# A hybrid transformer block's mixer: VectorE takes both decay multiplies, and the gated norm is spread over units

## What was changed

VectorE takes the multiply of both directions' `e_in` by `g_mask`, in an event "ssd_w" of its own at the head of the next unit, ahead of that unit's scores and maximum (and behind the scaling of the probabilities of the unit before). GpSimd no longer multiplies `e_in`; its multiply of `e_cum` is cut in two halves with a signal each. ScalarE makes the backward half of `e_cum` after the two exponentials, not before them. TensorE's matmuls of a chunk go by pairs of heads, and wait for each term where it is used. The second score buffer comes into use only after the last chunk's ssd_y. In the gated norm gs and gi are popped at one place of a unit, gz and gr at a later one, so that a step and the next lie in different units. The counts of the semaphores that are left follow.

```diff
--- before.py
+++ after.py
@@ -78,7 +78,7 @@
     ws_ready=1, trA=TR_A, trA_out=TR_A, trB=TR_B, trB_out=TR_B, xw_ready=STEPS, st_pe=STEPS, st_ready=STEPS,
     pm_pe=2, pm_out=2, s_ready=UNITS, max_ready=UNITS, exp_ready=UNITS, p_ready=UNITS, pv_pe=UNITS,
     pv_out=2 * ATT_HEADS, g_pe=TT, cb_pe=2 * TT, gm_ready=2 * TT, d_ready=TT, d_back_ready=TT, ecum_ready=2 * TT,
-    e_ready=2 * TT, w_ready=TT, w_back_ready=TT, cdec_ready=TT, xdt_ready=2 * TT, y_pe=TT, y_out=2 * TT, gz_ready=2,
+    e_ready=2 * TT, w_ready=2 * TT, cdec_ready=2 * TT, xdt_ready=2 * TT, y_pe=TT, y_out=2 * TT, gz_ready=2,
     gsq_ready=2, gss_pe=2, groot_ready=1, ginv_ready=1, m_early=2, m_hi_ready=KC, m_lo_ready=KC,
 )
 
@@ -331,7 +331,7 @@
         d_ready, d_back_ready = sem("d_ready"), sem("d_back_ready")
         ecum_ready = sem("ecum_ready")
         e_ready = sem("e_ready")
-        w_ready, w_back_ready = sem("w_ready"), sem("w_back_ready")
+        w_ready = sem("w_ready")
         cdec_ready = sem("cdec_ready")
         c_both_landed = sem("c_both_landed")
         xdt_ready = sem("xdt_ready")
@@ -486,8 +486,10 @@
             todo = list(chunks)
             last_c, two_buffers = None, None
             for u in range(len(units) + 3):
+                if last_c is not None:
+                    ev.append(("ssd_w", last_c, u))
                 if u < len(units):
-                    if two_buffers is None and not states and not todo:
+                    if two_buffers is None and not states and not todo and last_c is None:
                         two_buffers = u
                     ev.append(("S", u, units[u]))
                 if 2 <= u < len(units) + 2:
@@ -500,7 +502,7 @@
                 if last_c is not None:
                     ev.append(("ssd_y", last_c))
                     last_c = None
-                if gate_now and gates and gates[0][0] != "gi":
+                if gate_now and gates and gates[0][0] in ("gs", "gi"):
                     ev.append(gates.pop(0))
                 if todo and not states:
                     last_c = todo.pop(0)
@@ -508,9 +510,9 @@
                 for _ in range(2):
                     if states:
                         ev.append(states.pop(0))
-                if gate_now and gates:
+                if gate_now and gates and gates[0][0] in ("gz", "gr"):
                     ev.append(gates.pop(0))
-                elif gate_now and early and (early[0][1] < 4 or u >= 3 and units[min(u, len(units) + 2) - 3][0] > early[0][1] - 4):
+                elif gate_now and not gates and early and (early[0][1] < 4 or u >= 3 and units[min(u, len(units) + 2) - 3][0] > early[0][1] - 4):
                     ev.append(early.pop(0))
                 if u < len(units) and units[u][1] == 1 and units[u][0] + 1 < ATT_HEADS:
                     ev.append(("tr", "q", units[u][0] + 1))
@@ -788,15 +790,11 @@
                                                dts[:, cc, 4 * d:4 * d + 4].unsqueeze(2).to_broadcast([P, HEADS, HD_SSD]), ALU.mult)\
                                 .then_inc(xdt_ready, 1)
                         pool.wait_ge(ecum_ready, l * INCS["ecum_ready"] + 2 * n_y + 2)
-                        v = e_cum[:, :, :].rearrange("p (g r) s -> p g r s", r=2)
-                        pool.tensor_tensor(v, v, c_both[:, :, cc * P:(cc + 1) * P].unsqueeze(2).to_broadcast([P, 2, 2, P]), ALU.mult)\
-                            .then_inc(cdec_ready, 1)
-
-                        pool.wait_ge(e_ready, l * INCS["e_ready"] + 2 * n_y + 2)
-                        pool.wait_ge(gm_ready, l * INCS["gm_ready"] + 2 * n_y + 2)
-                        v = e_in[:, 1, :, :].rearrange("p (g r) s -> p g r s", r=2)
-                        pool.tensor_tensor(v, v, g_mask[:, 1, :, :].unsqueeze(2).to_broadcast([P, 2, 2, P]), ALU.mult)\
-                            .then_inc(w_back_ready, 1)
+                        for g in range(2):
+                            v = e_cum[:, 2 * g:2 * g + 2, :]
+                            pool.tensor_tensor(v, v, c_both[:, g, cc * P:(cc + 1) * P].unsqueeze(1).to_broadcast([P, 2, P]), ALU.mult)\
+                                .then_inc(cdec_ready, 1)
+
                         n_y += 1
                 sum_squares(2 * l + 1, r0)
 
@@ -1096,16 +1094,16 @@
                         for d in range(DIRS):
                             act.wait_ge(cb_pe, l * INCS["cb_pe"] + 2 * n_y + d + 1)
                             rows = slice(64 * d, 64 * d + 64)
+                            if d == 1:
+                                for h in range(HEADS):
+                                    ins = act.activation(e_in[:, 1, h, :], banks[:, 4, h * P:(h + 1) * P], ACT.Relu,
+                                                         bias=cs_tok[:, 1, cc, h:h + 1], scale=-1.0)
+                                ins.then_inc(d_back_ready, 1)
+                                act.wait_ge(d_ready, l * INCS["d_ready"] + n_y + 1)
+                                act.activation(e_in[:, 0, :, :], e_in[:, 0, :, :], ACT.Exp).then_inc(e_ready, 1)
+                                act.wait_ge(d_back_ready, l * INCS["d_back_ready"] + n_y + 1)
+                                act.activation(e_in[:, 1, :, :], e_in[:, 1, :, :], ACT.Exp, scale=-1.0).then_inc(e_ready, 1)
                             act.activation(e_cum[rows, :, :].rearrange("p h s -> p (h s)"), banks[rows, 5 - d, :], ACT.Exp).then_inc(ecum_ready, 1)
-
-                        for h in range(HEADS):
-                            ins = act.activation(e_in[:, 1, h, :], banks[:, 4, h * P:(h + 1) * P], ACT.Relu,
-                                                 bias=cs_tok[:, 1, cc, h:h + 1], scale=-1.0)
-                        ins.then_inc(d_back_ready, 1)
-                        act.wait_ge(d_ready, l * INCS["d_ready"] + n_y + 1)
-                        act.activation(e_in[:, 0, :, :], e_in[:, 0, :, :], ACT.Exp).then_inc(e_ready, 1)
-                        act.wait_ge(d_back_ready, l * INCS["d_back_ready"] + n_y + 1)
-                        act.activation(e_in[:, 1, :, :], e_in[:, 1, :, :], ACT.Exp, scale=-1.0).then_inc(e_ready, 1)
                         n_y += 1
                     elif e[0] == "gz":
                         act.wait_ge(gz_ready, l * INCS["gz_ready"] + e[1] + 1)
@@ -1577,7 +1575,7 @@
                         n_st += 1
                     elif e[0] == "S":
                         u, (h, t) = e[1], e[2]
-                        if u:
+                        if scaled < u - 1:
                             scale_probs(u - 1, units[u - 1][1])
                             scaled = u - 1
                         dve.wait_ge(s_ready, l * INCS["s_ready"] + u + 1)
@@ -1613,13 +1611,18 @@
                             dve.tensor_tensor(g_mask[:, d, :, :], banks[:, 6, 256:512].rearrange("p (g s) -> p g s", g=2),
                                               tri.unsqueeze(1).to_broadcast([P, 2, P]), ALU.mult).then_inc(gm_ready, 1)
                         n_y += 1
+                    elif e[0] == "ssd_w":
+                        u = e[2]
+                        if scaled < u - 1:
+                            scale_probs(u - 1, units[u - 1][1])
+                            scaled = u - 1
+                        dve.wait_ge(gm_ready, l * INCS["gm_ready"] + 2 * n_y)
+                        for d in range(DIRS):
+                            dve.wait_ge(e_ready, l * INCS["e_ready"] + 2 * n_y - 1 + d)
+                            v = e_in[:, d, :, :].rearrange("p (g r) s -> p g r s", r=2)
+                            dve.tensor_tensor(v, v, g_mask[:, d, :, :].unsqueeze(2).to_broadcast([P, 2, 2, P]), ALU.mult)\
+                                .then_inc(w_ready, 1)
                     elif e[0] == "ssd_y":
-
-                        dve.wait_ge(e_ready, l * INCS["e_ready"] + 2 * n_y - 1)
-                        dve.wait_ge(gm_ready, l * INCS["gm_ready"] + 2 * n_y)
-                        v = e_in[:, 0, :, :].rearrange("p (g r) s -> p g r s", r=2)
-                        dve.tensor_tensor(v, v, g_mask[:, 0, :, :].unsqueeze(2).to_broadcast([P, 2, 2, P]), ALU.mult)\
-                            .then_inc(w_ready, 1)
                         y_evac(e[1], n_y - 1)
                     elif e[0] == "gz":
                         dve.wait_ge(y_out, l * INCS["y_out"] + 2 * n_y)
@@ -1983,7 +1986,7 @@
                         if u == two_buffers:
 
                             pe.wait_ge(d_ready, l * INCS["d_ready"] + n_y)
-                            pe.wait_ge(d_back_ready, l * INCS["d_back_ready"] + n_y)
+                            pe.wait_ge(ecum_ready, l * INCS["ecum_ready"] + 2 * n_y)
                         elif u:
 
                             pe.wait_ge(exp_ready, l * INCS["exp_ready"] + (u if u < two_buffers else u - 1))
@@ -2042,15 +2045,20 @@
                         n_y += 1
                     elif e[0] == "ssd_y":
                         cc = e[1]
-                        pe.wait_ge(w_ready, l * INCS["w_ready"] + n_y)
```

(22 more changed lines are left out.)

## The computation

```python
# one direction; the other runs over flipped tokens
a_cs = jnp.cumsum(a, axis=-1)
Lmat = jnp.exp(segsum(a))                                  # decay inside the chunk
scores = jnp.einsum('bclhn,bcshn->bhcls', Cc, Bc) * Lmat
y_diag = jnp.einsum('bhcls,bcshp->bclhp', scores, x)
y_off = jnp.einsum('bclhn,bchpn,bhcl->bclhp', Cc, prev_states, jnp.exp(a_cs))
return (y_diag + y_off).reshape(Bsz, L, H, P), final

g = (y * jax.nn.silu(z)).reshape(Bsz, L, SSD_GROUPS, -1)   # gated_rmsnorm
g = g * lax.rsqrt(jnp.mean(g * g, axis=-1, keepdims=True) + EPS)
```

## Where the time went without the edit

| what | value |
|---|---|
| time, median of 3 runs | 1621.31 us (1619.05 to 1621.92) |
| the profiled execution's own time | 1627.24 us |
| its span | 1625.1 us, 22334 instructions |
| TensorE matmul busy | 1552.6 us, 96% |
| VectorE busy | 874.7 us, 54% |
| ScalarE busy | 590.8 us, 36% |
| GpSimd busy | 145.0 us, 9% |
| 225 to 276 us (chunks, first layer): TensorE, VectorE, ScalarE, GpSimd busy | 43.64, 31.89, 30.82, 21.16 us of 51 |
| 276 to 331 us (units and gated norm, first layer) | 50.89, 29.52, 28.15, 0.00 us of 55 |
| chain that ended last: TensorE, VectorE, ScalarE | 83%, 9%, 4% |

### One profiled run, no edit

One profiled execution on the slowest core, in us unless ns is written; L12 is line 12 of the kernel. 1 busy time (PEld: TensorE's weight loads), 2 busy tenths in 40 slices (PEclk: granted clock), 3 DMA queues, 4 the chain that ended last, 5 costly groups with the idle time before them and its releaser, 6 DMA issues.

```text
span 1625.1 us, 22334 instructions
## 1 busy us (share of the span) xinstructions
PE 1552.6 (96%) x9086; PEld 1402.3 (86%) x9086; DVE 874.7 (54%) x1182; ACT 590.8 (36%) x896; POOL 145.0 (9%) x150
## 2 busy tenths in 40 slices
PE   6999878999999999999999999997899999999999
PEld 4899757799999999999999998985788788888887
DVE  4687766555765554555544368457555533333333
ACT  6634535543622112222112245354555422222223
POOL 0321143001000000000000023014101000000000
PEclk9999979999999999999999999998999999999999
DMA  9554300012443333333331123220013233333322
GB/s 370 168 183 152 85 1 1 1 53 65 129 156 129 124 118 121 128 113 124 128 128 57 49 79 83 77 71 1 1 38 93 81 100 91 91 103 91 91 87 81
DMA packets 204219, 156.04 MB, mean 96 GB/s; under 512 B 8740, under 2 KB 189804, under 8 KB 204012
## 3 DMA queue, kind: packets, MB, share of 16 engines
q1 hardware_dynamic: 202700, 150.16, 29.9%
q10 hardware_dynamic: 1440, 4.78, 0.8%
HBM read 151.52 MB, written 2.10 MB: 95 GB/s over the span
## 4 chain that ended last, share of the span: by engine, by line
PE 83%; DVE 9%; ACT 4%; issue 3%; POOL 0%; DMA 0%; SPq 0%; DVEq 0%; POOLq 0%; ACTq 0%
PE banks L1783 68%; PE banks L1901 6%; PE banks L2020 1%; PE banks L1997 1%; PE banks L2053 1%; PE banks L1927 1%; DVE w_lo L1226 1%; DVE mod_sum L1251 1%; PE banks L2034 1%; DVE nrm L1328 1%; DVE h_lo L1322 1%; DVE e_in L1608 1%; DVE e_in L1621 1%; DVE neg_max L1589 1%; PE banks L1998 1%
## 5 line engine op out<-in xcount | busy, mean ns | idle before, releaser
L1226 DVE TENSOR_TENSOR w_lo<-raw,w_hi 128x1056 fp32r<-128x1056 f32 x184 | 245.0, 1331 | 299.8 <-ACT w_hi L834 299.0
L1783 PE MATMUL banks<-h_hi,w_hi 128*128 128x384 f32 (+3 forms) x1296 | 386.8, 357 | 9.7 <-DVE h_lo L1322 4.7
L1783 PE MATMUL banks<-h_lo,w_hi 128*128 128x384 f32 (+3 forms) x1296 | 382.6, 353 | 0.0
L1783 PE MATMUL banks<-h_hi,w_lo 128*128 128x384 f32 (+3 forms) x1296 | 382.2, 353 | 0.0
L834 ACT ACTIVATE w_hi<-raw 128x1056 fp32r<-128x1056 f32 x184 | 198.5, 1079 | 252.6 <-PE banks L1783 227.1
L1783 PEld LDWEIGHTS banks<-h_hi,w_hi 128*128 128x128 f32 x1296 | 235.3, 188 | 39.5 <-DVE h_lo L1322 10.2
L1783 PEld LDWEIGHTS banks<-h_hi,w_lo 128*128 128x128 f32 x1296 | 237.7, 189 | 16.8
L1783 PEld LDWEIGHTS banks<-h_lo,w_hi 128*128 128x128 f32 x1296 | 237.4, 189 | 15.8
L1783 PE MATMUL banks<-g_hi,w_hi 128*128 128x384 f32 (+1 forms) x528 | 160.0, 357 | 0.0
L1783 PE MATMUL banks<-g_hi,w_lo 128*128 128x384 f32 (+1 forms) x528 | 159.1, 355 | 0.0
L1251 DVE SCALAR_TENSOR_TENSOR mod_sum<-mod_ring,cond,mod_sum 128x1024 f32<-128x1024 f32 x126 | 158.1, 1296 | 1.4
(11 more groups left out here) (210 smaller groups left out, 1903.3 us busy)
## 6 DMA issues: line engine op xcount, KB each, us to landing
raw<-in_w_dram SPq DMA_DIRECT2D x120, 512.0 KB, 3.8
mod_ring<-in_w_mod_dram SPq DMA_DIRECT2D x96, 512.0 KB, 4.9
raw<-in_w_in_dram SPq DMA_DIRECT2D x32, 512.0 KB, 4.9
raw<-in_w_out_dram SPq DMA_DIRECT2D x16, 512.0 KB, 3.8
raw<-in_w_dram SPq DMA_DIRECT2D x16, 384.0 KB, 3.1
x_in<-in_x_dram ACTq DMA_DIRECT2D x4, 512.0 KB, 7.5
out_dram<-x_out SPq DMA_DIRECT2D x8, 256.0 KB, 2.3
inv_n<-in_count_dram ACTq DMA_DIRECT2D x4, 400.0 KB, 3.1
```

What stands on the lines that cost most here:

```text
L1226: dve.tensor_tensor(w_lo[n % 2][:, :], raw[n % 4][:, :], as_f32(w_hi[n % 2][:, :]), ALU.subtract).then_inc(lo_ready, 1)
L1783: ins = pe.matmul(to(p, a, b), ws[:, w], xs(k, a, b), start=(first and q == 0), stop=(last and q == 2))
```

## Measured

Change in run time: -1.2%.

The changed kernel takes 1604.14 us (median of 4 runs, 1602.97 to 1605.57) against 1621.62 us for the kernel before beside it (4 runs, 1619.05 to 1624.89). The ratio is 0.9877, 95% interval 0.9859 to 0.9895: by the ratio 1.23% or 19.9 us, by the medians (0.9892) 17.5 us.

What follows compares the result with a forecast made beforehand. The prediction took chunks to be bound by a loop through TensorE, ScalarE and VectorE. About 8 us from chunks plus 5 from the norm made 13, less about 3 for new waits: 1611 us, range 1604 to 1618.

Steps and rivals of the forecast that it cites:

- What bounds a chunk: State-space chunks: output matmuls wait 1.06 us for VectorE's decay multiply behind the row maximum; moved ahead, it ends near 255.8.
- The chunks' sum: State-space mixer, both layers: about 0.9 us saved in each of ten chunks, about 8 us, less a little at the ends.
- The gated norm: Gated norm behind the chunks: steps a unit apart remove most idle TensorE time, 2 to 3 us each layer, 5 together.
- The three microseconds taken off for new waits: Chunks: ScalarE's second e_cum half comes after both exponentials, so GpSimd's parts fall into VectorE's second multiply; about 3 us lost.
- The rival, 1628 us: Chunks and norm: GpSimd holds VectorE 1.3 us, TensorE stalls some 0.7 us a chunk, norm gains nothing; chance of slower 0.03.
- What reaches the end: Dense matmuls behind the mixer: bound by TensorE, so what is won in the mixer should reach the kernel's end.

## Looking back

### Why the prediction was right and where it was wrong

The main cause of the result: TensorE stands far less for other engines while state-space chunks and the gated norm are done between attention units. Its idle time between the first and the last chunk's end fell from 6.07 us in the first layer and 3.20 in the second to 1.41 and 1.39; from there to the dense matmuls it fell from 4.44 and 3.72 to 0.72 and 0.55. Spreading the gated norm's steps gives the larger share. In the kernel before, that alone took the time to 0.9924 (12.3 us less), and the stretches from the last chunk to the dense matmuls went from 55.12 and 45.15 to 48.95 and 41.13 us. The chunk's edits without the spread took it to 0.9951 (8.0 us less). The intervals of these two ratios meet (0.9899 to 0.9949, 0.9935 to 0.9967), but the traces give the same order: 10.2 us in the norm's stretches, 8.4 between the chunks. The whole change measured 0.9877, 19.9 us.

**What bounds a chunk: right.** The prediction said that the output matmuls wait for VectorE's decay multiply behind the row maximum, for 1.06 us, and that with the change they would start where the attention product ends. They do: over the kernel TensorE's matmuls stood 8.7 us for that multiply before, and after only two weight loads did, 0.5 us together. Moved back behind the maximum, the two multiplies gave a chunk of 8.67 us, with everything else of the change kept, against 7.28. The prediction also counted on GpSimd's multiply being gone. With GpSimd doing the backward half again, behind its late `e_cum` parts, a chunk took 8.89 us. How much the early place would give with GpSimd's old order was not run.

**The chunks' sum: near, by luck, as two errors cancel.** It said 0.9 us for each of ten chunks, about 8 us less a little. Measured from the first chunk's end to the last one's it is 5.64 + 2.72 = 8.4 us. A chunk in the middle gave 1.28, not 0.9: the 1.06 us of idle time and another 0.22, as the output matmuls take 1.58 us in place of 1.80. The prediction said that the 1.80 would stay. So six full intervals gave 7.7 us where ten chunks were counted; the last interval of each layer gave only 0.5 and 0.15 us (9.23 to 8.70, 9.33 to 9.18), and the first chunk of each lies in a stretch that moves with the clock.

**The gated norm: the step that failed.** It put the gated norm at "2 to 3 us for each layer, 5 together". It was 6.2 and 4.0, 10.2 together. It had read one wait, the one for root and reciprocal in the second layer (1.90 us), and took the rest as an estimate without a row. TensorE's timeline of the kernel before has three waits in each layer: 0.65, 0.65 and 1.90 us in the second, 1.12, 0.47 and 1.93 us in the first, 3.2 and 3.5 us. The waits went as the prediction said; their number and the first layer were left out of the sum. In the first layer the granted clock was also low soon behind the first wait, which ended at 281.04 us: 0.70 from 282 to 284 us and 0.50, which is 1.2 GHz, from 284 to 286. One unit's scores and transposes took 1.56 + 1.29 us in the chain in place of 0.87 + 0.66. With the steps spread the clock stays full there. The rest of each layer's gain, about 0.8 us in the second, is matmul groups that the chain shows longer behind an idle stretch (sums of squares 1.05 against 0.79 us).

**The three microseconds taken off for new waits: wrong in size.** It expected that GpSimd's two `e_cum` parts, now behind both exponentials, fall into VectorE's second multiply. They do meet, but there VectorE is first, and it is GpSimd that waits: its first part took 1.23 us and ended 0.59 us behind VectorE's second. With `e_cum` made and multiplied as before, a chunk took 7.16 us beside an attention unit of latent tokens and 7.06 beside one of context tokens, in place of 7.28, so the new order costs 1.2 us over the kernel by the traces, not 3.

**The rival, 1628 us, did not come.** It had GpSimd hold VectorE's second multiply for 1.3 us, TensorE stand some 0.7 us more a chunk, and the norm gain nothing. The two multiplies took 1.29 us together in the chunk that the timeline shows, with GpSimd's first part begun inside them.

**What reaches the end: right.** The prediction said that what is won in the mixer is not lost behind it. The stretch behind the first layer's mixer took 772.00 us before and 772.03 after, the one behind the second's 423.42 and 423.38 us.

So 8 + 5 - 3 should have been 8.36 + 10.17 = 18.53 us, the 1.2 us being already inside the first term. The norm is the larger part of the miss, 5.2 us. The two traces differ by 22.3 us; the other 3.8 us lie ahead of the end of each layer's first chunk and are not shown to come from the change. One kernel with unedited code there took 23.2 us from the second layer's first state matmuls to its first chunk's end, at full clock where two traces of the kernel before had 0.50 and took 26.5 and 26.6.

### What to carry to other kernels

When several stretches of a kernel wait in the same way, read TensorE's own idle time in each of them before pricing the change; one wait read and the rest guessed gave half of the gain here. A step that passes through other engines and returns can cost TensorE next to nothing if it leaves and returns in different units of the pipelined work; here its idle time there fell from 8.2 to 1.3 us. When two multiplies on two engines end within half a microsecond of each other, ask what the second would do once the first is moved: here neither arrangement with only one of them mended made a chunk shorter (8.67 and 8.89 us against 8.56).

### What the runs showed of the hardware

GpSimd and VectorE hold each other up in these multiplies. GpSimd first: in the kernel before its multiply ran from 254.97 to 256.24, VectorE's was issued at 255.57 and ended at 256.79, 0.55 us behind it, and took 1.22 us where it takes 0.68 alone. VectorE first: in the changed kernel GpSimd's first part, half the size, took 1.23 us (the two together 1.90) and ended 0.59 us behind VectorE's pair, as the chain says:

```profile
245.43 1.23 POOL e_cum L795
246.66 0.04 issue
246.70 1.12 PE banks L2061 x16
```

Both queued, in the changed kernel with VectorE's two moved behind the maximum: two and two multiplies took 1.86 and 1.87 us. The Trainium skill, page "SBUF — State Buffer", section "SBUF: two separate sides", has an exclusive lock between a GpSimd operation that reads SBUF and a VectorE operation with two SBUF inputs, as these are: whichever starts first holds it for the whole instruction, and the other blocks. These traces agree, with the numbers above.

ScalarE's change of tables for the norm's root stood in the chain of the kernel before:

```profile
1170.22 0.02 issue
1170.24 1.28 ACT L1117
1171.52 0.01 issue
1171.53 0.28 ACT gn_r L1117
```

It is 1.28 us with 0.02 us ahead and 0.01 behind. The Trainium skill, page "ScalarE: Activation LUTs", section "What ACT_TABLE_LOAD costs", states 1283 ns for the load and 1380 ns more for a drain; the load agrees, the drain does not show here, and by the measurement a switch behind a finished exponential cost 1.31 us. In the changed kernel the load is still done (1149.28 us, 1.28 long), but no longer in TensorE's way.

The low clock was not expected in either place. In the first layer it followed an idle 1.12 us of TensorE in the kernel before (0.50 from 284 to 286 us) and was not there once that idle time was gone (1.00). In the second layer, 15 to 18 us behind the first state matmuls, it was 0.50 in one kernel and 1.00 in another with the same code there.
